# Removing the 32 and 64 byte paddings between the on-chip buffers of a two-block float32 transformer kernel

## The chip, the cores and the metric

The kernel runs on one core of a Trainium2 chip. The time is the device time of one execution in microseconds. Before the change it is 2765.92 us, the median of three runs (2765.6 to 2766.36).

## The reference, cut to what matters

The program computes two transformer blocks on 256 tokens of width 2048, in float32. The first has stick-breaking attention, spatial gating and a squared-ReLU feed-forward of width 8192; the second has neighbourhood attention, a Fourier mix, a long convolution and a gated feed-forward of width 5632. Nearly all arithmetic is in the products with the weight matrices:

```python
proj = h @ w_in[l]                                   # first block, 2048 x 9216
merged = jax.nn.sigmoid(gate_a) * y_a + jax.nn.sigmoid(gate_b) * y_b
x = x + merged @ w_out[l]
x = x + jnp.square(jax.nn.relu(h2 @ w_ff1[l])) @ w_ff2[l]
...
mod = (s_lat @ ada_w[l] + ada_b[l])[:, None, :]      # second block
q, k, v, f, hy = split_projection(h @ w_in[l])
kc, vc = jnp.split(hc @ w_in[l][:, NA_WIDTH:3 * NA_WIDTH], 2, axis=-1)
x = x + g1 * (y @ w_out[l])
gate, up = jnp.split(h @ w_up, 2, axis=-1)
return (gelu(dwconv_centred(gate, conv_w, conv_b)) * up) @ w_down
```

## The kernel before

Activations lie with their channels over the 128 partitions and the 256 tokens along the row. A weight matrix is read in chunks of 512 rows by 512 columns, 1 MB each, into one of four slots of RAW. Each chunk is split in two parts that add up to the float32 values: ScalarE copies RAW into WH in the shorter type fp32r (line 477), VectorE subtracts WH from RAW and writes the rest to WL (line 882), each in two halves of 128x1024 elements, and WH and WL have two slots each. The activations are split in the same way, into XH and XL for the inputs of most products, HH and HL for the hidden layer of the feed-forwards, MH and ML for the merged branches of the first block (its output product), and CH and CL for the context of the second block.

TensorE then makes three matmuls for each 128x128 block of weights, high by high, high by low and low by high, and adds them up in PSUM. In the usual form (`ws`, lines 1589 to 1591) a block of weights is the stationary operand and 256 tokens are the moving one: 128x256 elements, 48 matmuls a chunk. In the token form (`tok`, lines 1600 to 1602), used for a few value projections, the activations are stationary and 512 columns of weights move: 128x512 elements.

Every engine has its own program, written out in order, with semaphores between them. A half of WH is written again once TensorE has finished the half chunk two chunks back (`pe_half`), RAW once both splits have read it (`hi_done`, `lo_done`). Between the chunks stand smaller pieces of work: sums over partitions for the norms (line 1662), column sums of the modulation product (lines 1650 and 1749), the attentions, the Fourier mix and the convolution.

Where every tile lies in a partition is written by hand. `at(name, shape, offset)` places it at byte `base + offset` of each partition, with `base = 16512`. A tile can share its bytes with others that live at another time. The names that the change touches:

- WH and WL, after RAW, which takes the first 32 KB.
- X (the residual), XH, XL, HH, HL and NT (which shares bytes with HH and HL).
- `CON`, where the constants start. `small = CON + 2176` and `AR = small + 5664` follow from it, and all tiles placed from AR on: among many others MH at `AR`, ML at `AR + 16 K`, CH at `AR + 40 K`, CL at `AR + 56 K`, the modulation's adab, adac and ada1b.
- `t1`, a scratch area in the bytes of HH and NT.
- Tiles of the Fourier mix and the convolution in the bytes of XH and XL (fcl, fU, hSD, dec, Ef and others).

Of the kernel before, what the change touches and what calls it, by code (L numbers as in the profile page):

```python
# [8 lines left out]
P = 128  # L9
T = 256  # L10
TT = T // P
D = 2048
KC = D // P
NB = 512
FT = NB // P
# [6 lines left out]
FNG = 4  # L22
HW = 512
# [127 lines left out]
def build_program(nc, d, out):  # L151
    f32, f32r = mybir.dt.float32, mybir.dt.float32r
# [5 lines left out]
    with ExitStack() as ctx:  # L158
        def at(name, shape, offset, dt=f32):
            return nc.alloc_sbuf_tensor_at(name, shape, dt, offset=base + offset)  # L160
# [4 lines left out]
        K = 1024  # L165

        RAW = at("RAW", [P, SLOTS, FT, NB], 0)
        WH = at("WH", [P, 2, FT, NB], 32 * K + 32, f32r)
        WL = at("WL", [P, 2, FT, NB], 48 * K + 32, f32r)
        X = at("X", [P, KC, T], 64 * K + 64)  # L170
        XH = at("XH", [P, KC, T], 80 * K + 64, f32r)
        XL = at("XL", [P, KC, T], 96 * K + 64, f32r)
        HH = at("HH", [P, 2, FT, T], 112 * K + 64, f32r)
        HL = at("HL", [P, 2, FT, T], 120 * K + 64, f32r)
        NT = at("NT", [P, KC, T], 112 * K + 64)
        CON = 128 * K + 64
        cols = at("cols", [P, NCOLS], CON)
        small = CON + 2176
        mats = at("mats", [P, 4, P], small)
# [27 lines left out]
        lnb = at("lnb", [P, 1024], AR + 44 * K)  # L207
        bsp = at("bsp", [P, 8, P], AR + 48 * K)
        wsp = at("wsp", [P, 8, P], AR + 52 * K)
        t1 = 112 * K + 64  # L210
        sgt = at("sgt", [P, 2, 2, T], t1 + 8 * K)
        qk_sq = at("qk_sq", [P, FT, T], t1)
        zs, zneg, lk, lsg, aw = (at(n, [P, 384], t1 + 1536 * k)
# [30 lines left out]
        P2 = at("P2", [P, 2, 2 * T], t1 + 4 * K)  # L244
        PT = at("PT", [P, 2, 4, T], t1 + 8 * K)
        SM = at("SM", [P, KC, T], AR + 8 * K)
        fcl = at("fcl", [P, TT, 2 * T], 80 * K + 64)
        fcd = at("fcd", [P, 2, P], 84 * K + 64)
        fU = at("fU", [P, FNG, 2 * T], 88 * K + 64)
        KS = at("KS", [P, 2, 5, HW], AR + 24 * K)  # L250
        zt = at("zt", [P, TT, HW], AR + 44 * K)
        YS = at("YS", [P, 4, HW], AR + 48 * K)
        hSD = at("hSD", [P, 2, 2, TT, HW], 80 * K + 64)
        dec = at("dec", [P, 2, TT, HW], 96 * K + 64)
        Ef = at("Ef", [P, TT, 6 * P], 104 * K + 64)
        pz = at("pz", [33, T], 110 * K + 64)
        w1h = at("w1h", [33, 64], 111 * K + 64)
        w2h = at("w2h", [64, 64], 111 * K + 64 + 512)
        w3h = at("w3h", [64, 2048], t1)
        hdn = at("hdn", [64, 2, T], AR + 52 * K)  # L260
        sr = at("sr", [64, 2, T], AR + 54 * K)
# [64 lines left out]
        def _(sp):  # L326
# [21 lines left out]
            for n in range(4):  # L348
                sp.dma_start(X[:, 4 * n:4 * n + 4, :], xq[n]).then_inc(x_in[n], 16)
            sp.dma_start(mats[:, :, :], d["mats"]).then_inc(sm["mats_in"], 16)  # L350
# [108 lines left out]
            for n in range(4):  # L459
                sp.wait_ge(sm["norm_h"], QUARTERS[N_LAST] + n + 1)  # L460
                sp.dma_start(out.rearrange("(k p) t -> p k t", p=P)[:, 4 * n:4 * n + 4, :],
                             NT[:, 4 * n:4 * n + 4, :]).then_inc(sm["outs"], 16)
            sp.wait_ge(sm["outs"], 64)

        @block.scalar
        def _(act):
# [3 lines left out]
            def high_half(c, h):  # L470
# [5 lines left out]
                hs = slice(HF * h, HF * h + HF)  # L476
                A(WH[:, c.base % 2, hs], RAW[:, c.base % SLOTS, hs], ACT.Copy).then_inc(hi_done, 1)  # L477

# [13 lines left out]
            def root(n, total):  # L492

                act.wait_ge(sm["norm_sum"], n + 1)
                if n:
                    act.wait_ge(sm["norm_h"], QUARTERS[n])
                own.did(A(rt[:, 0:T], bank(SUM_BANK[n])[:, 0:T], ACT.Ln, bias=epsc[:, 0:1], scale=1.0 / total))
                own.settle()
                A(rt[:, 0:T], rt[:, 0:T], ACT.Exp, scale=-0.5).then_inc(sm["norm_rt"], 1)  # L499

            def split_high(dst, src, n):

                A(dst[:, 4 * n:4 * n + 4, :], src, ACT.Copy).then_inc(x_hi, 1)

            def shifted_high(dst, src, shift, norm, n):

                act.wait_ge(sm["norm_h"], QUARTERS[norm] + n + 1)
                for k in range(4 * n, 4 * n + 4):
                    ins = A(dst[:, k, :], src[:, k, :], ACT.Identity, bias=shift(k))
                ins.then_inc(x_hi, 1)  # L510

            def norm_window(norm, e, c, shift=None):

                def first_high():

                    for h in range(2):
# [4 lines left out]
                        if shift is None:  # L521
                            ins = A(XH[:, 2 * h:2 * h + 2, :], NT[:, 2 * h:2 * h + 2, :], ACT.Copy)
                        else:
                            for k in (2 * h, 2 * h + 1):
                                ins = A(XH[:, k, :], NT[:, k, :], ACT.Identity, bias=shift(k))
                        ins.then_inc(x_hi if h else first_hi, 1)

                def quarter_high(n):
                    if shift is None:
                        act.wait_ge(sm["norm_h"], QUARTERS[norm] + n + 1)  # L530
                        split_high(XH, NT[:, 4 * n:4 * n + 4, :], n)
                    else:
                        shifted_high(XH, NT, shift, norm, n)

# [54 lines left out]
            def branch_high(n):  # L589

                done(Place(C_OAB - 4 + n))
                if n == 0:
                    act.wait_ge(sm["o_done"], HEADS)
                    act.wait_ge(sm["s_done"], 4)
                split_high(XH, (qT if n < 2 else uT)[:, 4 * (n % 2):4 * (n % 2) + 4, :], n)

# [54 lines left out]
            def hidden_high(j):  # L651
                act.wait_ge(sm["relu_sq"], j.value(1, 1))
                if j.since(1):
                    act.wait_ge(sm["hid_lo"], j.value())
                A(HH[:, j.base % 2], FQ[:, :, :], ACT.Copy).then_inc(sm["hid_hi"], 1)

# [154 lines left out]
            for n in range(2):  # L811
                act.wait_ge(sm["norm_h"], QUARTERS[N_A] + n + 1)
                split_high(XH, SM[:, 4 * n:4 * n + 4, :], n)
            root(N_F, 512)
# [22 lines left out]
            def hidden_high2(q, j):  # L837
                act.wait_ge(acc_free[q.slot], q.turns(2, 1))
                A(HH[:, j.base % 2], FQ[:, :, :], ACT.Copy).then_inc(sm["hid_hi"], 1)

# [29 lines left out]
        def _(dve):  # L870
# [4 lines left out]
            def low_half(c, h):  # L875

                dve.wait_ge(hi_done, c.value(2, h + 1))
                if c.since(2):
                    dve.wait_ge(pe_half, c.value(2, h - 3))
                hs = slice(HF * h, HF * h + HF)  # L880
                b = c.base % 2
                tt(WL[:, b, hs], RAW[:, c.base % SLOTS, hs], WH[:, b, hs].bitcast(f32), ALU.subtract)\  # L882
                    .then_inc(lo_done, 1)

            def low(c):
                low_half(c, 0)
                low_half(c, 1)
# [9 lines left out]
            def quarter(x, n):  # L897
                return x[:, 4 * n:4 * n + 4, :]
# [27 lines left out]
            def split_low(e, hi, lo, src, n):  # L926
                dve.wait_ge(x_hi, 4 * e + n + 1)
                tt(quarter(lo, n), src, quarter(hi, n).bitcast(f32), ALU.subtract).then_inc(x_lo, 1)
# [7 lines left out]
            def norm_window(norm, e, c, gain, finish, shift=None):  # L936

                def quarter_low(n):
                    if shift is None:
                        split_low(e, XH, XL, quarter(NT, n), n)  # L940
                    else:
                        shifted_low(e, XH, XL, NT, shift, n)

                def first_low(h):
# [6 lines left out]
                    if shift is None:  # L951
                        ins = tt(XL[:, t, :], NT[:, t, :], XH[:, t, :].bitcast(f32), ALU.subtract)
                    else:
                        for k in (2 * h, 2 * h + 1):
                            ins = stt(XL[:, k, :], NT[:, k, :], shift(k), XH[:, k, :].bitcast(f32),
                                      ALU.add, ALU.subtract)
# [7 lines left out]
                for k in range(4):  # L964
                    ins = stt(NT[:, k, :], X[:, k, :], gain(k), rt[:, 0:T], ALU.mult, ALU.mult)
                    if k % 2:
                        ins.then_inc(sm["norm_h"] if k == 3 else first_h, 1)
                first_low(0)
                first_low(1)
                scaled(NT, quarter(X, 1), gain, 1)  # L970
                scaled(NT, quarter(X, 2), gain, 2)
                quarter_low(1)
                low(c.plus(2))
                scaled(NT, quarter(X, 3), gain, 3)
                quarter_low(2)
# [4 lines left out]
            for n in range(4):  # L980
                dve.wait_ge(x_in[n], 16)
                squares(NT, X, n, n == 3)
                if n in (1, 2):
# [116 lines left out]
            def branch_low(n):  # L1100
                split_low(E_OAB, XH, XL, quarter(qT if n < 2 else uT, n % 2), n)

# [81 lines left out]
            def hidden_low(j, before=0):  # L1184
                dve.wait_ge(sm["hid_hi"], j.value(1, before + 1))
                tt(HL[:, j.base % 2], FQ[:, :, :], HH[:, j.base % 2].bitcast(f32), ALU.subtract)\
                    .then_inc(sm["hid_lo"], 1)
# [265 lines left out]
            for n in range(2):  # L1453
                split_low(E_OUT2, XH, XL, quarter(SM, n), n)
            products(1)
# [116 lines left out]
        def _(pe):  # L1572
# [10 lines left out]
            def ws(out, c, xh, xl, first, last, kk):  # L1583

                b = c.base % 2
                for f in range(FT):
                    cs = slice(f * P, (f + 1) * P)
                    wh, wl = WH[:, b, kk, cs], WL[:, b, kk, cs]
                    MM(out[:, f, :], wh, xh, start=first and f % 2 == 0, stop=False, skip_group_check=True)  # L1589
# [4 lines left out]
            def tok(out, c, xh, xl, first, last, kk):  # L1594

                b = c.base % 2
                wh, wl = WH[:, b, kk, :], WL[:, b, kk, :]
                for t in range(TT):
# [31 lines left out]
            def down(c, q, j, s, before=0):  # L1630

                if s == 0:
                    pe.wait_ge(sm["hid_lo"], j.value(1, before + 1))
                product(c, q, s, HH[:, j.base % 2], HL[:, j.base % 2])

# [468 lines left out]
```

## Time and profile before

| | |
|---|---|
| median of 3 runs | 2765.92 us |
| profiled execution, its own time | 2765.6 us |
| its span, first to last instruction | 2763.8 us |
| mean granted TensorE clock | 0.983 |
| TensorE matmuls | 2683.0 us busy, 21116 of them |
| TensorE weight loads | 2587.0 us busy |
| VectorE | 1899.2 us busy |
| ScalarE | 1178.4 us busy |
| moved by DMA | 558.37 MB, mean 202 GB/s |

The busy time of an engine is the time in which at least one of its instructions is recorded. Matmuls overlap each other in flight, so the length of one matmul is longer than the distance between two starts, and the product of count and mean length is more than the busy time. The distance between starts, over a stretch without interruption, is read in the timeline: the first number of a row is the start.

### The profile page before, as it was taken

How to read it: one execution, taken by the hardware profiler on the slowest of the kernel's cores; microseconds unless marked ns; L12 is line 12 of the kernel's file. 1: busy time of each engine (PE TensorE's matmuls, PEld its weight loads, DVE VectorE, ACT ScalarE, POOL GpSimd, SP SyncE). 2: the span in 40 equal slices, each digit the busy share in tenths (PEclk: the TensorE clock that was granted, in tenths of full speed). 3: DMA queues.
4: the chain of work that ended last, by engine and by line, in shares of the span. 5: the costliest groups of instructions: out<-in, count | busy, mean ns of one | idle time of the engine just before them, and what ended most of it. 6: DMA issues, size and time to landing. Idle time of an engine off the chain costs nothing. (4 is left out here: it accounts for less than half of the span.)

```text
span 2763.8 us, 51119 instructions
## 1 busy us (share of the span) xinstructions
PE 2683.0 (97%) x21116; PEld 2587.0 (94%) x21116; DVE 1899.2 (69%) x2409; ACT 1178.4 (43%) x1228; POOL 0.2 (0%) x4
## 2 busy tenths in 40 slices
PE   7999999998999999999999999999899999999998
PEld 7989999998999999999999899859899999999998
DVE  7778877886888788888872236756666665656566
ACT  4666554434543444343432233333444443434343
POOL 0000000000000000000000000000000000000000
PEclk9999999999999999999999999999999999999999
DMA  7666666675888888878743253404455554545453
GB/s 281 223 226 220 212 232 237 237 244 191 268 269 278 274 280 273 279 274 275 272 171 100 99 166 126 154 20 145 146 192 189 184 192 160 186 166 185 167 184 106
DMA packets 282686, 558.37 MB, mean 202 GB/s; under 512 B 10408, under 2 KB 16841, under 8 KB 282057
## 3 DMA queue, kind: packets, MB, share of 16 engines
q1 hardware_dynamic: 282104, 553.60, 58.5%
q8 instruction: 144, 2.36, 0.3%
q10 hardware_dynamic: 400, 2.11, 0.3%
q14 instruction: 38, 0.30, 0.0%
HBM read 553.57 MB, written 2.10 MB: 201 GB/s over the span
## 5 line engine op out<-in xcount | busy, mean ns | idle before, releaser
L882 DVE TENSOR_TENSOR WL<-RAW,WH 128x1024 fp32r<-128x1024 f32 x840 | 1018.9, 1223 | 699.8 <-ACT WH L477 692.1
L477 ACT ACTIVATE WH<-RAW 128x1024 fp32r<-128x1024 f32 x840 | 890.9, 1063 | 1404.1 <-PE PS L1591 1280.2
L1589 PE MATMUL PS<-XH,WH 128*128 128x256 f32 x4288 | 1215.9, 284 | 41.1 <-issue 27.5
L1590 PE MATMUL PS<-XL,WH 128*128 128x256 f32 x4288 | 1205.6, 281 | 0.0
L1591 PE MATMUL PS<-XH,WL 128*128 128x256 f32 x4288 | 1204.9, 281 | 0.0
L1589 PEld LDWEIGHTS PS<-XH,WH 128*128 128x128 f32 x4288 | 815.2, 190 | 46.9 <-issue 33.3
L1590 PEld LDWEIGHTS PS<-XL,WH 128*128 128x128 f32 x4288 | 815.6, 190 | 1.2 <-issue 0.7
L1591 PEld LDWEIGHTS PS<-XH,WL 128*128 128x128 f32 x4288 | 815.0, 190 | 0.0
L1589 PE MATMUL PS<-HH,WH 128*128 128x256 f32 x1728 | 482.8, 279 | 0.4 <-DVE X L1192 0.4
L1590 PE MATMUL PS<-HL,WH 128*128 128x256 f32 x1728 | 482.3, 279 | 0.0
L1591 PE MATMUL PS<-HH,WL 128*128 128x256 f32 x1728 | 482.2, 279 | 0.0
L1589 PEld LDWEIGHTS PS<-HH,WH 128*128 128x128 f32 x1728 | 324.8, 188 | 0.7 <-DVE X L1192 0.6
L1590 PEld LDWEIGHTS PS<-HL,WH 128*128 128x128 f32 x1728 | 324.8, 188 | 0.0
L1591 PEld LDWEIGHTS PS<-HH,WL 128*128 128x128 f32 x1728 | 324.8, 188 | 0.0
L1097 DVE SCALAR_TENSOR_TENSOR ada1c<-ada1b,ctmp,ada1c 128x512 f32<-128x512 f32 x240 | 164.4, 745 | 0.6 <-DMA ada1b<-in_ada_w 0.4
L1231 DVE SCALAR_TENSOR_TENSOR adac<-adab,ctmp,adac 128x512 f32<-128x512 f32 x224 | 157.1, 743 | 0.7 <-DMA adab<-in_ada_w 0.5
L1600 PE MATMUL PS<-WH,XH 128*128 128x512 f32 x224 | 91.2, 407 | 0.0
L1602 PE MATMUL PS<-WH,XL 128*128 128x512 f32 x224 | 89.1, 398 | 0.0
L1601 PE MATMUL PS<-WL,XH 128*128 128x512 f32 x224 | 89.0, 397 | 0.0
L1192 DVE TENSOR_TENSOR X<-PS,X 128x1024 f32<-128x1024 f32 x64 | 77.8, 1216 | 0.0
L1521 DVE SCALAR_TENSOR_TENSOR X<-PS,mod,X 128x256 f32<-128x256 f32 x176 | 72.7, 476 | 2.0 <-PE PS L1591 2.0
L1589 PE MATMUL PS<-MH,WH 128*128 128x256 f32 x256 | 72.1, 282 | 0.8 <-DVE WL L882 0.8
(240 smaller groups left out, 1888.2 us busy)
## 6 DMA issues: line engine op xcount, KB each, us to landing
RAW<-in_w_ff SPq DMA_DIRECT2D x128, 1024.0 KB, 5.4
RAW<-in_w_in SPq DMA_DIRECT2D x112, 1024.0 KB, 5.1
RAW<-in_w_up SPq DMA_DIRECT2D x88, 1024.0 KB, 4.8
adab<-in_ada_w SPq DMA_DIRECT2D x128, 512.0 KB, 4.7
RAW<-in_w_down SPq DMA_DIRECT2D x44, 1024.0 KB, 5.0
ada1b<-in_ada_w SPq DMA_DIRECT2D x64, 512.0 KB, 5.9
RAW<-in_w_out SPq DMA_DIRECT2D x32, 1024.0 KB, 5.0
RAW<-in_w_oa SPq DMA_DIRECT2D x8, 1024.0 KB, 5.1
```

Source lines behind the costliest of these rows:

```text
L477: A(WH[:, c.base % 2, hs], RAW[:, c.base % SLOTS, hs], ACT.Copy).then_inc(hi_done, 1)
L882: tt(WL[:, b, hs], RAW[:, c.base % SLOTS, hs], WH[:, b, hs].bitcast(f32), ALU.subtract)\
L1097: stt(acc, w, x, acc, ALU.mult, ALU.add)
L1192: tt(quarter(X, s), acc_ws(q.slot), quarter(X, s), ALU.add).then_inc(acc_free[q.slot], 1)
L1231: ins = ts(acc, w, x, None, ALU.mult) if n == 0 else stt(acc, w, x, acc, ALU.mult, ALU.add)
L1521: ins = stt(X[:, 4 * s + k, :], acc_ws(q.slot)[:, k, :], mod[:, 5 * KC + 4 * s + k, 0:1], X[:, 4 * s + k, :], ALU.mult, ALU.add)
L1589: MM(out[:, f, :], wh, xh, start=first and f % 2 == 0, stop=False, skip_group_check=True)
L1590: MM(out[:, f, :], wh, xl, start=False, stop=False, skip_group_check=True)
L1591: ins = MM(out[:, f, :], wl, xh, start=False, stop=last, skip_group_check=True)
L1600: MM(out[:, t, :], h, wh, start=first, stop=False)
L1601: MM(out[:, t, :], h, wl, start=False, stop=False)
L1602: ins = MM(out[:, t, :], l, wh, start=False, stop=last)
```

## The change

The extra 32 bytes after RAW and the extra 64 bytes after WL are taken out of all offsets. WH and WL move down by 32 bytes in each partition, every tile above them by 64. RAW stays. No instruction, no order, no size and no wait is changed: on all five engines the two programs have the same instructions in the same order.

```diff
-        WH = at("WH", [P, 2, FT, NB], 32 * K + 32, f32r)
-        WL = at("WL", [P, 2, FT, NB], 48 * K + 32, f32r)
-        X = at("X", [P, KC, T], 64 * K + 64)
-        XH = at("XH", [P, KC, T], 80 * K + 64, f32r)
-        XL = at("XL", [P, KC, T], 96 * K + 64, f32r)
-        HH = at("HH", [P, 2, FT, T], 112 * K + 64, f32r)
-        HL = at("HL", [P, 2, FT, T], 120 * K + 64, f32r)
-        NT = at("NT", [P, KC, T], 112 * K + 64)
-        CON = 128 * K + 64
+        WH = at("WH", [P, 2, FT, NB], 32 * K, f32r)
+        WL = at("WL", [P, 2, FT, NB], 48 * K, f32r)
+        X = at("X", [P, KC, T], 64 * K)
+        XH = at("XH", [P, KC, T], 80 * K, f32r)
+        XL = at("XL", [P, KC, T], 96 * K, f32r)
+        HH = at("HH", [P, 2, FT, T], 112 * K, f32r)
+        HL = at("HL", [P, 2, FT, T], 120 * K, f32r)
+        NT = at("NT", [P, KC, T], 112 * K)
+        CON = 128 * K
         cols = at("cols", [P, NCOLS], CON)
         small = CON + 2176
...
-        t1 = 112 * K + 64
+        t1 = 112 * K
...
-        fcl = at("fcl", [P, TT, 2 * T], 80 * K + 64)
-        fcd = at("fcd", [P, 2, P], 84 * K + 64)
-        fU = at("fU", [P, FNG, 2 * T], 88 * K + 64)
+        fcl = at("fcl", [P, TT, 2 * T], 80 * K)
+        fcd = at("fcd", [P, 2, P], 84 * K)
+        fU = at("fU", [P, FNG, 2 * T], 88 * K)
...
-        hSD = at("hSD", [P, 2, 2, TT, HW], 80 * K + 64)
-        dec = at("dec", [P, 2, TT, HW], 96 * K + 64)
-        Ef = at("Ef", [P, TT, 6 * P], 104 * K + 64)
+        hSD = at("hSD", [P, 2, 2, TT, HW], 80 * K)
+        dec = at("dec", [P, 2, TT, HW], 96 * K)
+        Ef = at("Ef", [P, TT, 6 * P], 104 * K)
```

The three small tiles pz, w1h and w2h of the convolution's filter move in the same way.

## Rows read from the trace of the kernel before

**Rows 1.** The page: busy us, share, instructions; TensorE's clock in 40 slices.

```profile
PE 2683.0 (97%) x21116; PEld 2587.0 (94%) x21116; DVE 1899.2 (69%) x2409; ACT 1178.4 (43%) x1228; POOL 0.2 (0%) x4
...
PEclk9999999999999999999999999999999999999999
```

**Rows 2.** Waits: who waited for whom, us in total, times, longest us.

```profile
ACT WH L477 <- PE PS L1591: 1280.2, 725, 10.6
DVE WL L882 <- ACT WH L477: 692.1, 454, 8.8
...
PE PS L1589 <- DVE WL L882: 5.3, 4, 2.8
```

**Rows 3.** Groups by form: line, engine, out<-in, shape, count | busy us, mean ns | idle before.

```profile
L1589 PE MATMUL PS<-XH,WH 128*128 128x256 f32 x4288 | 1215.9, 284 | 41.1 <-issue 27.5 <-DVE XL L952 6.4 <-DVE WL L882 4.6
...
L882 DVE TENSOR_TENSOR WL<-RAW,WH 128x1024 fp32r<-128x1024 f32 x840 | 1018.9, 1223 | 699.8 <-ACT WH L477 692.1 <-issue 3.9
L477 ACT ACTIVATE WH<-RAW 128x1024 fp32r<-128x1024 f32 x840 | 890.9, 1063 | 1404.1 <-PE PS L1591 1280.2 <-PE PS L1602 120.4 <-DMA RAW<-in_w_in 3.2
...
L1589 PE MATMUL PS<-HH,WH 128*128 128x256 f32 x1728 | 482.8, 279 | 0.4 <-DVE X L1192 0.4
...
L1600 PE MATMUL PS<-WH,XH 128*128 128x512 f32 x224 | 91.2, 407 | 0.0
...
L1589 PE MATMUL PS<-MH,WH 128*128 128x256 f32 x256 | 72.1, 282 | 0.8 <-DVE WL L882 0.8
...
L1186 DVE TENSOR_TENSOR HL<-FQ,HH 128x1024 fp32r<-128x1024 f32 x27 | 32.8, 1216 | 0.0
```

**Rows 4.** Timeline (start us, length us, engine, line, what), matmuls on XH, second block.

```profile
2089.81 0.28 PE L1589 MATMUL PS<-XH,WH 128*128 128x256 f32 x1
...
2130.06 0.28 PE L1589 MATMUL PS<-XH,WH 128*128 128x256 f32 x1
```

**Rows 5.** Timeline, matmuls on XH in the first feed-forward.

```profile
742.03 0.28 PE L1591 MATMUL PS<-XH,WL 128*128 128x256 f32 x1
...
757.93 0.28 PE L1591 MATMUL PS<-XH,WL 128*128 128x256 f32 x1
```

**Rows 6.** Timeline, matmuls on MH (two stretches) and on CL (one).

```profile
581.81 0.28 PE L1589 MATMUL PS<-MH,WH 128*128 128x256 f32 x1
...
621.73 0.28 PE L1589 MATMUL PS<-MH,WH 128*128 128x256 f32 x1
...
638.33 0.28 PE L1589 MATMUL PS<-MH,WH 128*128 128x256 f32 x1
...
647.85 0.28 PE L1589 MATMUL PS<-MH,WH 128*128 128x256 f32 x1
...
1449.18 0.28 PE L1590 MATMUL PS<-CL,WH 128*128 128x256 f32 x1
...
1453.26 0.28 PE L1590 MATMUL PS<-CL,WH 128*128 128x256 f32 x1
```

**Rows 7.** Timeline, token form, first with CH stationary, then with XH.

```profile
1504.03 0.39 PE L1600 MATMUL PS<-WH,CH 128*128 128x512 f32 x1
...
1508.15 0.39 PE L1600 MATMUL PS<-WH,CH 128*128 128x512 f32 x1
...
1509.54 0.40 PE L1600 MATMUL PS<-WH,XH 128*128 128x512 f32 x1
...
1513.74 0.40 PE L1600 MATMUL PS<-WH,XH 128*128 128x512 f32 x1
```

**Rows 8.** Stretches: window, its us, busy us (count) by engine, PEclk, DMA share, GB/s.

```profile
2090.00:2130.00 40.00, 40.00 (x345) 40.00 (x344) 23.39 (x32) 16.61 (x17) 0.00 (x0) 1.00 0.56 191
1000.00:1040.00 40.00, 40.00 (x346) 40.00 (x345) 32.66 (x36) 15.80 (x15) 0.00 (x0) 1.00 0.82 278
```

More of the change, by code:

```diff
@@ L252, in build_program @@
         YS = at("YS", [P, 4, HW], AR + 48 * K)
-        hSD = at("hSD", [P, 2, 2, TT, HW], 80 * K + 64)
-        dec = at("dec", [P, 2, TT, HW], 96 * K + 64)
-        Ef = at("Ef", [P, TT, 6 * P], 104 * K + 64)
-        pz = at("pz", [33, T], 110 * K + 64)
-        w1h = at("w1h", [33, 64], 111 * K + 64)
-        w2h = at("w2h", [64, 64], 111 * K + 64 + 512)
+        hSD = at("hSD", [P, 2, 2, TT, HW], 80 * K)
+        dec = at("dec", [P, 2, TT, HW], 96 * K)
+        Ef = at("Ef", [P, TT, 6 * P], 104 * K)
+        pz = at("pz", [33, T], 110 * K)
+        w1h = at("w1h", [33, 64], 111 * K)
+        w2h = at("w2h", [64, 64], 111 * K + 512)
         w3h = at("w3h", [64, 2048], t1)
```

## The prediction

> **What bounds the kernel.** I read the page's busy shares first, then the waits, the groups by form, and last the starts of single matmuls in the timeline. TensorE is busy 97% of the span with the granted clock at 9 tenths or more in all 40 slices, which is the 2.4 GHz level but for short stretches, while VectorE is at 69% and ScalarE at 43% [rows 1]. The waits say the same from the other side: ScalarE's split of the weights (WH, line 477) waits 1280.2 us for matmuls, VectorE's (WL, line 882) waits 692.1 us for ScalarE, and TensorE's own wait for WL comes to 5.3 us in 4 places [rows 2]. So nearly all of the time is the number of matmuls times their pitch, the time from one start to the next. The split products make up the bulk: 3 x (4288 + 1728) = 18,048 matmuls of 128x256 with the moving operand XH, XL, HH or HL and the stationary one WH or WL, 3 x (256 + 128) = 1,152 with MH, ML, CH or CL in place of XH, and in the token form, where the weights move and the activations stand, 3 x 224 of 128x512 with XH and 3 x 64 with CH [rows 3] (CH, not among those rows, has 128 and 64 on each of the three lines). The reader should see that the mean of 284 ns in those rows is the latency of one matmul, several being in flight, and not what it costs. The pitch is.
>
> **The pitch has a few fixed values.** From the starts at the two ends of unbroken stretches:
> - XH stage: 2130.06 - 2089.81 = 40.25 us for 345 matmuls, 116.67 ns each [rows 4].
> - XH, another stretch: 757.93 - 742.03 = 15.90 us for 135, 117.78 ns [rows 5].
> - MH: 621.73 - 581.81 = 39.92 us for 339, 117.76 ns; later 647.85 - 638.33 = 9.52 us for 84, 113.33 ns. CH: 1453.26 - 1449.18 = 4.08 us for 36, 113.33 ns [rows 6].
> - Token form: XH 4.20 us for 18, 233.3 ns; CH 4.12 us for 18, 228.9 ns [rows 7]. Per 256 columns that is again 116.67, and 114.4.
>
> Two things follow. The extra of one kind over another is not the other engines' or the DMA's doing: 40 us with the DMA engines 56% busy hold 345 matmuls on XH and 40 us at 82% hold 346, at VectorE 23.39 and 32.66 us [rows 8]. And MH has two pitches at the same addresses, so what is locked in is a relative timing of the stream of columns and the load of the next weights. It is entered after a gap or after another kind of matmul and then kept for hundreds of matmuls. Going through all starts, XH and HH stand at 116.67 in about nine tenths of the time and at 117.8 in the rest (mean 116.77), and never at 113.33; MH and CH stand at 117.8 in 49 of 77 groups of twelve, at 113.3 in the others, and at 116.67 in none (mean 116.7 for MH, 114.1 for CH, 115.9 together).
>
> **What separates them is, as far as the code shows, the address.** The base, 16512, is a multiple of 128. Modulo 128 bytes WH and WL start at 32 before, XH, XL, HH, HL at 64, and everything from AR on (MH, ML, CH, CL) at 64 + 2176 + 5664 = 7904, which is 96. The steps inside the tiles (512 and 1024 bytes, 2048 for a row of weights) leave this alone. So activations and weights differ by 32 for XH and HH, by 64 for MH and CH.
>
> **The change, part by part.** No instruction is added, removed or reordered on any engine; only addresses differ, by -32 bytes for WH and WL, -64 for all that lies above, and 0 for RAW. No two tiles that were apart now overlap, so no wait is new. After it, modulo 128: WH, WL, XH, XL, HH, HL all at 0; MH, ML, CH, CL at 32. The difference for XH and HH goes from 32 to 0, for MH and CH from 64 to 32.
> - MH and CH (1,152 matmuls) then have the difference that XH has now, and I give them its 116.67: 1,152 x (116.67 - 115.9) = +0.9 us, and in the token form 192 x (233.3 - 228.9) = +0.8 us. Bounds: all of them to 113.33 gives -3.0 us, all to 117.8 gives +2.2 us.
> - XH and HH (18,048 and 672 of the token form) come to a difference that no pair of split operands has in this trace. It is 0 modulo 64, which MH and CH share, but not their 64 modulo 128. The ends from the nearest rows are 113.33 (the short pitch of MH) and, as one more step of the same size (116.67 - 113.33 = 3.33 ns) upward, 120.0. The first is 18,048 x (113.33 - 116.77) = -62 us and with the token form at 2 x 113.33 another -4; the second is 18,048 x 3.23 = +58 us and +5. I take the value between, 117.77: it is the only pitch seen with both differences, it is what MH held for its longest unbroken stretches, and where both operands start at the same low address the two reads have more reason to meet than at present, not less (argued, no row shows it). 18,048 x (117.77 - 116.77) = +18.0 us; token form 672 x (235.5 - 233.2) = +1.5 us.
> - ScalarE and VectorE: the split of 128x1024 takes 1063 and 1223 ns with RAW and WH 32 bytes apart; the nearest forms at other distances (HL from FQ and HH) take 1216 [rows 3]. Seven ns either way on 840 pairs is 6 us of an engine that waits 692 us, and it lies beside the matmuls. If TensorE went to 113.33, a chunk of 48 matmuls would last 5.44 us, VectorE in its fullest stretch would go from 82% to 84% [rows 8], so nothing becomes late next.
> - DMA: RAW, the goal of nearly all bytes, stays where it is. The others move by 64 bytes. I put 0; 1 MB in about 5 us is loaded several chunks ahead.
> - Gaps of TensorE at the norms and around 1800 us: unchanged, since they are set by instruction lengths on the two other engines.
>
> Sum: 0.9 + 0.8 + 18.0 + 1.5 = +21 us. The profiled execution took 2765.6 us around its span of 2763.8; the median shown is 2765.9. The forecast is 2786.
>
> **A rule to weigh.** The rows show that the pitch on the same line of code depends on which tile moves, 116.67 against 113.33 [rows 4, 6]. The Trainium skill, page "SBUF — State Buffer", section "Who interferes with whom", says that TensorE has two independent read ports, one for the moving operand and one for the weights, and that it never waits on anyone. By that alone start addresses would not matter and the time would stay 2766; this trace agrees that other engines do not slow it, but nothing in the rule accounts for the two pitches of MH.
>
> **Rivals.**
> - Faster: what counts is the distance modulo 64, and it is now 0 as with MH and CH, which have the two pitches 113.33 and 117.77. For it: XH never reaches 113.33 now and both tiles at distance 0 modulo 64 do. If the short one holds throughout: -62 - 4 + 2 = -64 us, 2702. If the two pitches share the time evenly (115.55): 18,048 x -1.22 = -22, with the token form and MH about -22, 2744. Against it: the pitch is chosen at each entry, by groups of column sums every 45 us in the first feed-forward and seldom in the second, and MH spent 46 of 58 groups in the long one. It ends faster as soon as more than about a quarter of the stretches are at the short pitch.
> - Unchanged: the difference between XH and MH is not the low address bits but where the tiles lie (MH and CH are the only ones above byte 155,000) or what precedes them; then nothing moves more than a few microseconds: 2766. It is also what would come if aligned tiles fell into the present 116.67.
> - Worse: with all four operands at the same place of a 128-byte line each load meets the stream, and the pitch takes one more step, to 120.0: +58 + 5 + 2 = +65 us, 2830. For it: of the distances 64, 32 and 0 the first allows 113.33, the second 116.67. Against: the 117.77 of MH breaks that order.
>
> **How the numbers follow.** Forecast (117.77) 0.32; worse 0.15; unchanged 0.21; faster with mixed pitches 0.20; faster throughout 0.12. A difference under 0.2%, 5.5 us, can't be told from none. Faster: 0.32 and a little of the unchanged case, 0.33. Slower: 0.47 and as much, 0.48. Same 0.19. The range takes in all but the short pitch throughout and what is beyond 120: 2715 to 2832. Within the forecast's own case it is 2778 to 2792.
>
> **What would show it.** In the changed kernel the starts in an unbroken XH or HH stretch, say 345 matmuls of the second feed-forward, take 345 x 117.77 = 40.6 us by the forecast, 39.1 us at 113.33, 40.25 if nothing changed, 41.4 in the worse case. MH and CH should lose their 113.33 and show 116.67; if they keep both old pitches, the low bits are not the cause. ScalarE's and VectorE's lengths stay within 10 ns, and the granted clock stays as it is. I am wrong if the pitch of XH falls, and wrong about the cause if the time moves while the pitches do not.

## The result

The changed kernel takes 2816.08 us (median of 4 runs, 2814.7 to 2817.86) against 2765.76 us for the kernel before on the same chip. The ratio is 1.0184, 95% interval 1.017 to 1.0199: slower, 50 us, where +20 us was forecast. The profiled execution has a span of 2811.5 us, 47.7 us more than before.

The page of the changed kernel, its line 1 and the clock row of line 2, to be read beside [rows 1]:

```profile
PE 2733.0 (97%) x21116; PEld 2643.1 (94%) x21116; DVE 1900.2 (68%) x2409; ACT 1175.5 (42%) x1228; POOL 0.2 (0%) x4
...
PEclk9999999999999999999999999999999999999999
```

TensorE is busy 50.0 us longer with the same 21116 matmuls. VectorE and ScalarE do the same work in the same time, and wait longer for TensorE. The waits of the changed kernel, against [rows 2], and its groups by form, against [rows 3]:

```profile
ACT WH L477 <- PE PS L1591: 1341.4, 729, 10.5
DVE WL L882 <- ACT WH L477: 736.7, 485, 8.7
...
PE PS L1589 <- DVE WL L882: 4.2, 4, 2.3
```

```profile
L1589 PE MATMUL PS<-XH,WH 128*128 128x256 f32 x4288 | 1231.5, 287 | 39.6 <-issue 26.9 <-DVE XL L952 7.0 <-DVE WL L882 3.5
...
L882 DVE TENSOR_TENSOR WL<-RAW,WH 128x1024 fp32r<-128x1024 f32 x840 | 1019.9, 1223 | 746.6 <-ACT WH L477 736.7 <-issue 3.9
L477 ACT ACTIVATE WH<-RAW 128x1024 fp32r<-128x1024 f32 x840 | 887.7, 1059 | 1459.5 <-PE PS L1591 1341.4 <-PE PS L1602 114.8 <-DMA RAW<-in_w_in 3.2
...
L1600 PE MATMUL PS<-WH,XH 128*128 128x512 f32 x224 | 89.3, 399 | 0.0
```

ScalarE waits 61 us longer for TensorE, TensorE itself waits no longer than before for anybody. So it is the pitch (the time from one start to the next), and the timeline of the changed kernel shows it (first number: start of the matmul):

```profile
129.87 0.39 PE L1600 MATMUL PS<-WH,XH 128*128 128x512 f32 x1
...
136.67 0.39 PE L1600 MATMUL PS<-WH,XH 128*128 128x512 f32 x1
...
599.73 0.28 PE L1589 MATMUL PS<-MH,WH 128*128 128x256 f32 x1
...
619.80 0.28 PE L1589 MATMUL PS<-MH,WH 128*128 128x256 f32 x1
...
2139.80 0.28 PE L1589 MATMUL PS<-XH,WH 128*128 128x256 f32 x1
...
2179.76 0.28 PE L1589 MATMUL PS<-HH,WH 128*128 128x256 f32 x1
```

- XH and HH: 39.96 us for 333 matmuls, 120.00 ns, where 345 took 40.25 us before [rows 4]. Going through all starts in groups of twelve, 85% of the XH groups and nine tenths of the HH groups stand at 120.0, nearly all others between 118.2 and 120.4 (mean 119.97 over both), from the first chunk to the last. Neither 116.67 nor 117.78 is left as a value that holds.
- MH: 20.07 us for 171, 117.4 ns. The 113.33 of [rows 6] is gone.
- Token form with XH: 6.80 us for 30, 226.7 ns, against 233.3 in [rows 7]. This one became faster.

### The profile page after: what moved, and what is told of

It is laid out like the page before. It is cut to its first block and busy times, and to the rows that moved or that the text cites. A ratio compares the mean times of both kernels' runs of the same rounds, so it can differ in the third digit from the quotient of the medians.

```text
span 2811.5 us, 51119 instructions
## 1 busy us (share of the span) xinstructions
PE 2733.0 (97%) x21116; PEld 2643.1 (94%) x21116; DVE 1900.2 (68%) x2409; ACT 1175.5 (42%) x1228; POOL 0.2 (0%) x4
## 5 line engine op out<-in xcount | busy, mean ns | idle before, releaser
L882 DVE TENSOR_TENSOR WL<-RAW,WH 128x1024 fp32r<-128x1024 f32 x840 | 1019.9, 1223 | 746.6 <-ACT WH L477 736.7
L477 ACT ACTIVATE WH<-RAW 128x1024 fp32r<-128x1024 f32 x840 | 887.7, 1059 | 1459.5 <-PE PS L1591 1341.4
L1589 PE MATMUL PS<-XH,WH 128*128 128x256 f32 x4288 | 1231.5, 287 | 39.6 <-issue 26.9
L1590 PE MATMUL PS<-XL,WH 128*128 128x256 f32 x4288 | 1221.8, 285 | 0.0
L1591 PE MATMUL PS<-XH,WL 128*128 128x256 f32 x4288 | 1221.4, 285 | 0.0
L1589 PEld LDWEIGHTS PS<-XH,WH 128*128 128x128 f32 x4288 | 830.7, 194 | 44.9 <-issue 31.9
L1590 PEld LDWEIGHTS PS<-XL,WH 128*128 128x128 f32 x4288 | 830.9, 194 | 1.2 <-issue 0.7
L1591 PEld LDWEIGHTS PS<-XH,WL 128*128 128x128 f32 x4288 | 830.4, 194 | 0.0
L1589 PE MATMUL PS<-HH,WH 128*128 128x256 f32 x1728 | 489.3, 283 | 0.0
L1590 PE MATMUL PS<-HL,WH 128*128 128x256 f32 x1728 | 489.0, 283 | 0.0
L1591 PE MATMUL PS<-HH,WL 128*128 128x256 f32 x1728 | 489.0, 283 | 0.0
L1589 PEld LDWEIGHTS PS<-HH,WH 128*128 128x128 f32 x1728 | 331.3, 192 | 0.0
```

What stands on the lines that cost most here:

```text
L1590: MM(out[:, f, :], wh, xl, start=False, stop=False, skip_group_check=True)
L1591: ins = MM(out[:, f, :], wl, xh, start=False, stop=last, skip_group_check=True)
```

## The experiments

All kernels below differ in addresses only unless the text says otherwise. "Distance" is the start address of the activations minus that of the weights in the same partition. The steps inside the tiles are multiples of 512 bytes and do not change it modulo 256. Each ratio is taken against the kernel before as it ran beside that run, with a median of 2762.47 us for the first four, 2766.11 for the two at distance 192 and 2766.61 for the last; single executions of it lay between 2757.0 and 2771.6 us. The change took XH and HH from 32 to 0, and MH and CH from 192 to 160 (64 and 32 modulo 128).

### Distance or absolute address: only X moved down

```diff
-        X = at("X", [P, KC, T], 64 * K + 64)
-        XH = at("XH", [P, KC, T], 80 * K + 64, f32r)
-        XL = at("XL", [P, KC, T], 96 * K + 64, f32r)
+        X = at("X", [P, KC, T], 64 * K + 32)
+        XH = at("XH", [P, KC, T], 80 * K + 32, f32r)
+        XL = at("XL", [P, KC, T], 96 * K + 32, f32r)
```

This is against the kernel before; the tiles that share the bytes of XH and XL move along.

> The kernel before with only X, XH, XL and their aliases moved down by 32 bytes, so that XH, WH and WL all start at 32 modulo 128 (distance 0, but not at a multiple of 128); HH stays at distance 32 and MH at 64. Theory (what counts is the distance between moving and stationary operand modulo 128): 120.00 ns on XH, 116.67 on HH, 113.3 or 117.8 on MH; 12,864 matmuls of XH at +3.2 ns less the token form's gain of some 3 us give +38 us, about 2804. Rival 1 (start at a multiple of 128 is what costs): XH stays at 116.67, time 2766. Rival 2 (the weights and RAW at the same phase cost): 2766 too.

Measured: 2800.65 us, ratio 1.0138 (1.012 to 1.0156). Its timeline, two starts on XH and two on HH:

```profile
2129.88 0.28 PE L1589 MATMUL PS<-XH,WH 128*128 128x256 f32 x1
...
2159.76 0.28 PE L1589 MATMUL PS<-XH,WH 128*128 128x256 f32 x1
...
2162.96 0.28 PE L1589 MATMUL PS<-HH,WH 128*128 128x256 f32 x1
...
2180.98 0.28 PE L1589 MATMUL PS<-HH,WH 128*128 128x256 f32 x1
```

XH takes 29.88 us for 249 matmuls, 120.00 ns, with all operands at 32 and none at a multiple of 128. HH, still at distance 32, takes 18.02 us for 153, 117.78 ns. Both rivals fall, the multiple of 128 and the common phase with RAW (the weights are 32 bytes away from it here). That HH stood at 117.78 in most of its stretches and not at 116.67 was a miss of the expectation: distance 32 allows both.

### Other distances in the full kernel

```diff
         WH = at("WH", [P, 2, FT, NB], 32 * K, f32r)
         WL = at("WL", [P, 2, FT, NB], 48 * K, f32r)
...
-        XH = at("XH", [P, KC, T], 80 * K, f32r)
...
-        HH = at("HH", [P, 2, FT, T], 112 * K, f32r)
...
-        CON = 128 * K
+        XH = at("XH", [P, KC, T], 80 * K + x, f32r)
...
+        HH = at("HH", [P, 2, FT, T], 112 * K + h, f32r)
...
+        CON = 128 * K + c
```

X, XL, HL and the tiles that share bytes with them move along. Here x, h and c stand for 64, 64, 64, then 96, 128, 128, then 32, 96, 96.

> The changed kernel with everything from X up moved by 64 again, WH and WL staying at 0: XH and HH at distance 64 from the weights, MH and CH at 96; WH still at the same phase as RAW. Theory of the distance: XH and HH get the pitches that MH had before, 113.33 or 117.78; between 2702 (all short) and 2786 (all long), MH as before 116.7 to 117.5 or new. Rival 1 (multiples of 128 cost): the weights are still at a multiple, 116.67 to 120. Rival 2 (RAW and the weights at one phase): stays at 120.0 and 2816.

Measured: 2778.81 us, ratio 1.0053 (1.0031 to 1.0076). XH and HH stood mostly at 117.78, a fourteenth of the groups of twelve of XH and a ninth of those of HH at 113.33. The rival with RAW falls again: the weights lie at RAW's phase here, and no group stands at 120.0. That the weights lie at a multiple of 128 costs nothing either, since 113.33 occurs.

> The changed kernel with XH and XL moved up by 96 and HH, HL and all above by 128. XH at distance 96, HH at 128, MH at 160 from the weights. Theory of the distance modulo 128: HH 120.00 as at distance 0, MH about 117.4 as at 32, XH unknown, 113.3 to 117.8. With XH at 116.7 the time is about 2783. Rival (a period of 64): XH as at 32, 116.67. Rival (a period of 256 or more): HH is not 120.0.

Measured: 2813.41 us, ratio 1.0188 (1.0171 to 1.0206). XH at 96 stood at 120.0, dearer than any value expected, HH at 128 between 118.2 and 119.1 (mean 118.7), not at 120.0. So the period is neither 64 nor 128, and the time is 30 us over the expected 2783.

> The changed kernel with XH and XL moved up by 32, HH, HL and all above by 96; WH and WL stay at 0. XH at distance 32, HH at 96, MH and CH at 128, which is 0 modulo 128. Theory of the distance: XH 116.67 (116.7 to 117.5), HH as XH in the run with distance 96, MH 120.00. Rival (MH and CH are different for where they lie, not for the low bits): MH stays within 113.3 to 117.8 and never shows 120.0. Time about 2770.

Measured: 2790.33 us, ratio 1.01 (1.008 to 1.0119). XH at 32: 116.67 and 117.78, in a ratio of two to one. HH at 96: 120.0. The expected time was 2770; HH's 5,184 matmuls at 120.0 and not at 116.7 make 17 of the 20 us between. MH:

```profile
599.99 0.28 PE L1589 MATMUL PS<-MH,WH 128*128 128x256 f32 x1
...
619.79 0.28 PE L1589 MATMUL PS<-MH,WH 128*128 128x256 f32 x1
```

19.80 us for 165, 120.0 ns. AR lies at 96 + 7840 = 7936 here, a multiple of 256, so MH is at distance 0. The rival by which MH differs for where it lies falls, and with HH at 128 the period is seen to be 256, not 128 as the expectation had it.

### TensorE alone

The two blocks are left out. The operands are copied into place once; after that only matmuls run, with eight moving tiles XA, XB, ... at distances 0, 32, ... 224:

```diff
+            for r in range(5):
+                for k in range(4):
+                    for f in range(4):
+                        cs = slice(f * P, (f + 1) * P)
+                        MM(out_ws(f), WH[:, k, cs], XA[:, k, :], start=True, stop=True)
+                        MM(out_ws(f), WH[:, k, cs], YA[:, k, :], start=True, stop=True)
+                        MM(out_ws(f), WL[:, k, cs], XA[:, k, :], start=True, stop=True)
```

> TensorE alone: nothing of the two blocks is computed. Operands are put in place once, then only matmuls run, in 40 stretches, with no DMA, ScalarE or VectorE work beside them but a 16-element copy between stretches. The moving tile lies at distance 0, 32, ... 224 bytes modulo 256 from the weights: the three split products (twice, entered after a gap and after eight small matmuls), one product alone, the token form, and bfloat16. Theory (TensorE's own two reads meet, period 256 bytes): the three products give about 120.0 ns at 0, 116.67 or 117.8 at 32, 113.3 or 117.8 at 64, 120.0 at 96, 118.7 at 128, 117.3 at 160, 113.3 or 117.8 at 192, 118.2 at 224; the token form 227 at 0 and 233 elsewhere; bfloat16, with half the bytes, flat near 107 to 110. Rival (the writes of ScalarE and VectorE or the DMA's into RAW meet TensorE's reads): all distances alike, at or below 113.3 ns.

Its lines by source, with the number of matmuls, their lengths and the first and last start. XA is at 0, XB at 32, XG at 192, BA in bfloat16 at 0:

```profile
L216 PE MATMUL PS<-XA,WH x80: 278/283/387, 56.7 to 85.2; 128*128 128x256 f32 x80
L276 PE MATMUL PS<-XG,WH x80: 276/276/387, 231.6 to 258.6; 128*128 128x256 f32 x80
L375 PE MATMUL PS<-XA,WH x192: 278/283/384, 529.0 to 552.0; 128*128 128x256 f32 x192
L417 PE MATMUL PS<-XG,WH x192: 276/276/384, 669.8 to 691.5; 128*128 128x256 f32 x192
L511 PE MATMUL PS<-BA,WB x192: 272/273/283, 899.3 to 920.1; 128*128 128x256 bf16 x192
```

The three split products (every third matmul in its line, 237 steps) take 28.5 us at 0 and 27.0 us at 192. One product alone takes 23.0 and 21.7 us for 191 steps. The first few steps of each stretch are longer. From there on each keeps one value, or, at 128, 160 and 224 and in the token form at 96 and 128, goes to and fro around a mean (at 128 groups of six between 118.0 and 119.2). The starts give:

| distance | split products, ns | token form, ns | seen in a full kernel |
|---|---|---|---|
| 0 | 120.0 | 226.7 | 120.0 |
| 32 | 117.8, 116.7 | 233.3 | 116.7 or 117.8 |
| 64 | 117.8 (113.3 in a later run) | 233.3 | 117.8 or 113.3 |
| 96 | 120.0 | 234.3 | 120.0 |
| 128 | 118.7 | 232.4 | 118.7 |
| 160 | 117.3 | 233.3 | 117.4 |
| 192 | 113.3 | 228.9 | 113.3 or 117.8 (MH before) |
| 224 | 118.3 | 233.3 | 118.3 |

The last column rests on XH, HH, MH and CH of the runs above, the kernel before and the changed one. MH of the run with 96 and 128 lies at 288, that is 32 modulo 256, and had the pitches of 32. One product alone gives the same column as three (at 32 the 117.8). That the token form took 228.9 at 192, and not 233, was not expected. Nothing but TensorE works in these stretches, so TensorE is enough for the whole effect, and the rival with the other engines' or the DMA's traffic falls. Between the distances only the address of the activations changes, not the weights' or the output's in PSUM; that what meets is the read of the columns and that of the next weights is argued from this. In bfloat16, with half the bytes per element, the pitch is 109.2 at all eight distances (20.8 us for 191 steps). The Trainium skill, page "TensorE: Matmul & The Clock Gate", section "Back-to-back issue gap", gives 262 cycles for 256 columns, 109.2 ns at 2.4 GHz, as the gap between two matmuls taken by themselves: the bfloat16 rows agree, the float32 ones lie 4 to 11 ns above.

### Everything at 192

```diff
-        XH = at("XH", [P, KC, T], 80 * K, f32r)
+        XH = at("XH", [P, KC, T], 80 * K + 192, f32r)
...
-        HH = at("HH", [P, 2, FT, T], 112 * K, f32r)
+        HH = at("HH", [P, 2, FT, T], 112 * K + 192, f32r)
...
-        CON = 128 * K
+        CON = 128 * K + 288
...
-        small = CON + 2176
+        small = CON + 1920
```

> The changed kernel with X, XH, XL, HH, HL and their aliases moved up by 192 bytes and the constants and all above by 288 (with 256 bytes taken out of the unused room behind cols), so that XH, HH, MH and CH all lie at distance 192 modulo 256 from WH and WL. Theory (the distance sets the pitch, and 192 allows 113.33): with 113.33 throughout 18,048 x (113.33 - 116.77) = -62 us, the token form at 228.9 -3 us, MH and CH -3 us, together about 2698. If the stretches stand at 117.78 as MH mostly did before: about 2784. A mixture lies between. Rival (in the full kernel the other engines spoil the short pitch, which TensorE alone keeps): 117.8 nearly everywhere, 2784.

Measured: 2739.58 us, ratio 0.9912 (0.988 to 0.9944), a mixture. Six tenths of the groups of twelve of XH and of HH stand at 113.33, most others at 117.78, so the rival falls. The token form at 192 is a mixture as well: two thirds of its groups on XH stand near 228.9 and nearly all others at 233.3, where all on CH are, though before the change CH had 228.9 at the same distance.

> As the run with distance 192 everywhere, but with the weights at 32 and all else 32 bytes higher: the same distances at other absolute addresses. Theory (only the distance counts): the same pitches and the same time within 0.5%. Rival (the absolute address counts too, or the pitch is drawn anew in each execution): another share of stretches at 113.33, any time between 2698 and 2784.

Measured: 2732.68 us, ratio 0.9873 (0.9835 to 0.9911), the fastest of all. Against the kernel before, X, XH, XL, HH, HL and their aliases lie at 224 in place of 64, and CON at 320 with 256 bytes less behind cols. The two runs agree within 0.3%, as the distance alone has it. The short pitch stands in other places, though (MH in 44 of 60 groups in the run above, in 12 of 60 here), and with one trace of each kernel the runs do not show whether another execution would have the same pattern. Two thirds of the XH groups stand at 113.33, one third at 117.78. Which it is follows a pattern. The stretches of TensorE between column sums in the first feed-forward (window, its us, busy us, count, clock, DMA share, GB/s):

```profile
800.00:842.00 42.00, 42.00 (x359) 1.00 0.83 282
846.00:887.00 41.00, 41.00 (x364) 1.00 0.84 282
891.00:933.00 42.00, 42.00 (x359) 1.00 0.81 272
937.00:978.00 41.00, 41.00 (x364) 1.00 0.81 278
```

A window counts the matmuls that reach into it, so 0.28 us are added: 42.28 / 359 = 117.8 ns, 41.28 / 364 = 113.4 ns, in turn, at the same clock and nearly the same DMA. Each group of column sums (8 matmuls in the records) turns it over, in both runs at 192. In the run with distance 64 the same groups left 117.78 as it was.

### What decides between the two, TensorE alone

> TensorE alone again; nothing of the two blocks is computed. It asks what decides between 113.33 and 117.78 at distance 192, and which operand counts. Stretches at 192 are entered after one to eight small matmuls, straight from each other distance, and straight from the token form; then XH at 192 with XL elsewhere and the other way round; then one product at distances in steps of 4, 8, 16 and 24 bytes past 192, 0 and 64. Theory: the pitch at 192 is fixed by how it is entered, so some entries give 117.78 and stay there; each matmul has the cost of its own moving tile's distance, so XH at 0 and XL at 192 give about (2 x 120.0 + 113.3) / 3 = 117.8. Rival (192 always gives 113.33 when nothing else runs, and the other engines set the long pitch): 113.33 after every entry.

Lines of the first four entries at distance 192 (after 1, 2, 3 and 4 small matmuls), and of XG, at 192, with the low part at 0 and at 32:

```profile
L216 PE MATMUL PS<-XG,WH x32: 281/281/363, 55.9 to 66.9; 128*128 128x256 f32 x32
L226 PE MATMUL PS<-XG,WH x32: 276/276/364, 67.7 to 78.3; 128*128 128x256 f32 x32
L236 PE MATMUL PS<-XG,WH x32: 276/276/363, 79.2 to 89.8; 128*128 128x256 f32 x32
L246 PE MATMUL PS<-XG,WH x32: 281/281/364, 91.0 to 102.0; 128*128 128x256 f32 x32
...
L458 PE MATMUL PS<-XG,WH x48: 280/281/364, 319.9 to 336.6; 128*128 128x256 f32 x48
L468 PE MATMUL PS<-XG,WH x48: 279/284/364, 338.6 to 355.6; 128*128 128x256 f32 x48
```

93 steps take 11.0 or 10.6 us. After 1, 4, 5 and 8 small matmuls the pitch is 117.78, after 2, 3, 6 and 7 it is 113.33, and it stays for the 96 matmuls of the stretch. Entered straight from a stretch at 0, 32, 96, 128 or 224, or from the token form, it is 113.33; from one at 160 and from one at 64 it is 117.78 (the latter had itself run at 113.33). So what ran ahead decides, without any other engine; the rival falls. The second half of the theory falls as well: XH at 0 with XL at 192 does give 117.8, but XH at 192 with XL at 32 gives 120.0, XH at 128 with XL at 192 121.1, and no mixed pair reaches 113.33. The pitches of the operands do not average; a step depends on the one before. One product at 4 bytes past 0 gives 123.3, at 8 and 24 past it 120.0, at 16 past it 113.3; at 4, 8, 16 and 24 past 192 120.0, 121.4, 119.2 and 120.6, past 64 117.8, 120.6, 120.0 and 120.0.

```diff
+            for n in range(4):
+                MM(bank(6)[:, 0:T], WH[:, 0, 0:P], XA[:, 0, :], start=True, stop=True)
```

> TensorE alone; nothing of the two blocks is computed. Question: can a few matmuls at distance 0 ahead of a stretch at distance 192 make sure of the short pitch? Each of eight entries (1 to 8 small matmuls) is followed by 0, 1, 2, 4 or 8 matmuls at distance 0. Theory (the two reads keep a relative timing; a stream at another distance moves it): without them half of the entries give 117.78, with 4 or 8 all give 113.33. Rival (the number of small matmuls alone decides): the same four entries stay at 117.78 whatever comes between. Further: one product at all odd multiples of 16 bytes, of which 16 gave 113.4 and 208 119.1 before, and the split products at 16.

With 4 or 8 matmuls at distance 0 ahead, and with a single one, all eight entries gave 113.33; with two, the four entries after an odd number of small matmuls gave 117.78. With none, the odd numbers other than 1 gave 113.33 and the even ones 117.78, another pattern than in the run before with the same numbers: the number of small matmuls alone does not decide, what ran ahead of them counts too. The odd multiples of 16 bytes: 16 and 112 gave 113.3, the others 117.1 to 120.0; but the split products at 16 gave 118.7, 116.7 or 113.3 by entry.

### Four matmuls at distance 0 in the full kernel

```diff
+            def relock():
+                for n in range(4):
+                    MM(bank(5)[:, 0:T], XH[:, 0, 0:P], XH[:, 0, :], start=True, stop=True)
...
                     if s == 3 and not first:
                         sum_columns(a.plus(-1))
+                        relock()
...
             def ff2_step(j):
                 c, q = ff2_place(j)
+                relock()
```

> The run with distance 192 everywhere and the weights at 32, and four matmuls of XH by XH (distance 0, into an unused bank) after each group of column sums in the first feed-forward and at the head of each step of the second. Theory (the relative timing of the two reads is reset by them, 113.33 follows): in the first feed-forward every second step stood at 117.78, 22 us long with 188 matmuls twice over, so about 7 steps of 380 matmuls x 4.4 ns = 12 us less, against 26 x 4 x 0.12 = 12 us for the added matmuls in all; in the second the one long stretch of 130 us at 117.78 becomes 5 us shorter. All starts at 113.33 after each reset, time 2715 to 2735, the spread between executions smaller. Rival (what follows depends on more than the last matmuls): the alternation stays, time 2740 to 2750.

The added matmuls have XH on both sides, where the run on TensorE alone had the weights and XA. Measured: 2773.18 us, ratio 1.0034 (1.0015 to 1.0054), slower than without them, and slower than either theory had it; the 12 executions lie between 2762.3 and 2789.4, no closer together than the 4 without them (2718.3 to 2738.0). Two stretches of TensorE in the first feed-forward, and the first matmul after the pause between them:

```profile
783.00:870.00 87.00, 87.00 (x770) 1.00 0.86 290
870.00:884.00 14.00, 8.84 (x52) 0.76 0.67 230
```

```profile
877.30 0.58 PE L1589 MATMUL PS<-XH,WH 128*128 128x256 f32 x1 [5.16 <-issue]
```

In the first feed-forward the alternation is gone: 87.28 / 770 = 113.4 ns for two whole steps, and so in five pairs of steps. But the pitch is not reset, it is kept. Of the 14 groups of column sums with the four matmuls behind them, 11 found the stream at 113.33 and left it there, and the last three, behind the pause at 1263 us, found it at 117.78 and left it there as well. One stretch of each kind, then two of the second feed-forward with nothing between them but four added matmuls, and last one of the second feed-forward in the kernel without them:

```profile
1232.00:1258.00 26.00, 26.00 (x232) 1.00 0.80 264
1331.00:1375.00 44.00, 44.00 (x376) 1.00 0.73 244
```

```profile
2650.00:2669.00 19.00, 19.00 (x170) 1.00 0.53 170
2672.00:2714.00 42.00, 42.00 (x359) 1.00 0.52 177
```

```profile
2201.00:2243.00 42.00, 42.00 (x373) 1.00 0.59 189
```

With 0.28 us added these are 113.3, 117.8, 113.4, 117.8 and 113.4 ns. In the second feed-forward the four matmuls did harm: in both places where they stand within a stream at 113.33 it goes on at 117.78, and five times they leave 117.78 as it is (three more stand behind a pause). There 435 of 509 groups of twelve stand at 117.78 with them and 93 of 517 without them, which at 4.44 ns a matmul is 18 us. So the theory of the reset falls, and the rival is right that more than the last matmuls counts, though the alternation did not stay.

The other loss is in the first feed-forward. At each of the five turns of its loop TensorE now stands still for 4.2 to 5.2 us, 22.5 us in all, waiting for no engine ("issue"), and the granted clock is at its lower level for 3.4 to 6.8 us about each (0.76 on average over the 14 us above). No such gap is in that loop without the added matmuls. The loop's body became 16 instructions of TensorE longer (8 weight loads and 8 matmuls for two steps). That the gap is the fetching of a body grown too long is argued from this, not shown. From one profiled execution to the other (2727.2 and 2778.4 us) the first feed-forward is 35 us longer and the second 18. The idea held on TensorE alone and is a loss in this kernel.

## Why the prediction was wrong, step by step

- **That the pitch of the split matmuls is what the change moves**: right. TensorE's busy time grew by 50.0 us, VectorE's by 1.0, ScalarE's fell by 2.9, and no instruction was added or moved.
- **That the distance of the two operands is the cause**: right, shown by the run with X alone moved down and by TensorE alone. Modulo 128 was wrong; it is 256 (distance 128 gave 118.7, distance 0 120.0). So the reading that MH goes to the distance that XH had (32) was wrong too: it went to 160, with 117.5 ns on average over all starts of MH and not 116.67.
- **XH and HH at 117.77**: this is the step that failed. The ends were worked out as 113.33 and 120.0, and I took the value between, as the only one seen at both distances. It came out at the upper end, 120.00, the price of the rival "worse". That this end was hit so exactly is luck: it was the step between 113.33 and 116.67 drawn on once more, from a reason (one place of a 128-byte line) that distance 128 does not bear out. The argument that equal low addresses give the two reads more reason to meet than at present got 1.00 ns in my sum, and 3.20 were measured. The reasoning that order in the distances 64, 32 and 0 pointed there and that MH's 117.77 spoke against it mistook one of two pitches of one distance for a rule over distances. The term measured 18,048 x (119.97 - 116.77) = +58 us in place of +18.
- **Token form**: forecast +1.5 us, measured 233.2 to 228.0 on average, 672 x -5.2 = -3.5 us. The same distance is among the dearest in one form and the cheapest in the other.
- **MH and CH**: +0.9 and +0.8 forecast; 1,152 x (117.5 - 115.9) = +1.8 and 192 x 4.3 = +0.8 measured.
- **Sum**: with the measured pitches 58 - 3.5 + 2.6 = +57 us, the span grew by 47.7. Of the 9 us between, up to 6 lie in the clock, an estimate: its lower level was granted for 95.5 us of the span before and 83.0 us of this one (mean clock 0.983 and 0.985), and half of the difference is work gained where TensorE was not idle. That shorter time comes and goes between executions: the kernels with other distances had means from 0.981 to 0.986. The rest I have not traced.
- **Other engines and the DMA**: nothing, as forecast. 1223 ns against 1223 for VectorE's split, 1059 against 1063 for ScalarE's.
- **The rule weighed**: TensorE has two read ports and waits for nobody (the Trainium skill, "SBUF — State Buffer", "Who interferes with whom"). The runs agree on the other engines: the pitches of the full kernel are those of TensorE alone. They do not fit two reads of TensorE that are independent, and the measurement decides: in fp32r the same instructions take 113.3 to 120.0 ns by the distance of the two operands, with nothing else running.
- **The chances**: slower had 0.48, and the right price 0.15, with a period of 128 and not 256 behind it. The cases with a gain or no effect, 0.53 together, rested on a period of 64 or on no effect of the address, and two distances in the trace were too few to rank them against the rest.

## What to carry to other kernels

Where TensorE is the bound and streams four-byte operands, measure its pitch from start to start in an unbroken stretch; the mean length of a matmul hides it, and two kernels with the same instructions can differ by 3%. Then move one operand by 32 bytes at a time and read the pitch again: of the multiples of 32, 192 modulo 256 was the best here for the usual form (113.3; the two-byte form's 109.2 was reached by none) and took 1.3% off the kernel before, 3% off the changed one. Tidy, equal alignment of all buffers was among the worst choices.

## What the runs showed of the hardware that was not expected

- The pitch of 128x256 matmuls in fp32r, each with its own weights, depends on the distance of its two operands modulo 256: 113.33, 116.67, 117.33, 117.78, 118.3, 118.7 or 120.00 ns at multiples of 32, up to 123.3 between them. In bfloat16 it is 109.2 at all.
- At 192 and 64 two values are stable, 113.33 and 117.78, for hundreds of matmuls, and at 32 two others, 116.67 and 117.78. What came before picks one: in the full kernel at 192 a group of column sums turned it over each time, at 64 it did not. Times spread more where two values are possible, 2766.6 to 2791.1 us in 10 executions at 64 against 2814.7 to 2817.9 in 4 at 0, where one value was seen; that the pitch is what differs between those executions is likely but not shown, as each kernel has one trace, and their mean clocks differ too (0.982 to 0.987 at 64).
- Four matmuls at distance 0 put into a stream do not set its pitch at 192: behind small matmuls they gave 113.33, behind column sums the pitch stayed as it was, and within a stream at 113.33 it became 117.78.
- A loop body of TensorE's program that grew by 16 instructions brought a standstill of 4.2 to 5.2 us at each turn, with 3.4 to 6.8 us of the lower clock about it. Why is not shown.
